# Two-block transformer on one core: the eight later conditioning chunks are reduced on GpSimd instead of TensorE

### What is the reference?

```python
def first_block(x, c, w_ada, b_ada, ...):          # x: 256 x 1024, all float32
    cond = jax.nn.silu(c)                          # 1 x 1024
    mod = cond @ w_ada[layer] + b_ada[layer]       # 1024 x 6144: 24 MB of weights
    sh_m, sc_m, g_m, sh_f, sc_f, g_f = [m[:, None, :] for m in jnp.split(mod, 6, axis=-1)]
    h = rms_norm(x, norm_mix[layer]) * (1.0 + sc_m) + sh_m
    x = x + g_m * hybrid_mixer(h, w_in[layer], ...)
    h = rms_norm(x, norm_ffn[layer]) * (1.0 + sc_f) + sh_f
    ...                                            # x + g_f * (32 experts, top 4, of h)
# then second_block: mixer with memory attention, and a second set of 32 experts
```

### What was edited?

The eight later chunks no longer go through TensorE's accumulation. GpSimd waits until the chunk has landed, multiplies it in its slot by the conditioning vector (broadcast along the columns), adds it up in three halving steps over the eight groups of rows, and writes the 128x512 remainder to one of two buffers (in `KMTo`, 512 columns each). The slot is free when GpSimd has done the last addition. TensorE then sums over the partitions with a matrix of ones: one matmul of 512 columns for p = 2 and 5, four of a single column for p = 3 and 4. VectorE's copies of these chunks are gone, and the output for p = 3 and 4 is read from four adjacent columns. The first four chunks stay as they were.

```diff
--- before.py
+++ after.py
@@ -220,7 +220,6 @@
     WR1, SK, SV, WAXo = A(8192, 8, 32), A(9216, 2, 128), A(9472, 2, 128), 9728
     WA, WX = A(WAXo, 4, 128), A(WAXo + 512, 4, 128)
     B2, CT = A(HT, 1024, part=(32, 64)), A(HT + 1024, 256, part=(32, 64))
-    MRG = [A(GMo + 128 * i, 128) for i in range(2)]
     DQ, DK, DV, SQ = (RG_(4, 1024 * i, 2, 512) for i in range(4))
     DQK = RG_(4, 0, 32, 64)
     SQT, SK2, KT2, OTK = RG_(4, 0, 4, 256), RG_(4, 1024, 2, 256), RG_(4, 1536, 2, 256), RG_(4, 3072, 2, 512)
@@ -297,6 +296,8 @@
     wkv = kpn(a["w_mem_kv_2"][0])
 
     LATE = {1: (2, 1), 5: (3, 0), 9: (3, 1)}
+    LATE_ADA = [("ada", p, h) for p in range(2, 6) for h in range(2)]
+    LATE_SUM = [A(KMTo + 512 * i, 512) for i in range(2)]
     LATE_BIAS = 14
     MEMORY = 21
     HALF = lambda h: slice(512 * h, 512 * h + 512)
@@ -312,7 +313,10 @@
             turn[lane] = k + 1
             i = lane[k % len(lane)]
             if held[i] is not None:
-                q.wait_ge(done, pe[("free",) + held[i]])
+                if held[i] not in LATE_ADA:
+                    q.wait_ge(done, pe[("free",) + held[i]])
+                if held[i] in LATE_ADA:
+                    q.wait_ge(s_pool, pool[("free",) + held[i]])
                 if held[i][0] in ("w1", "w2"):
                     q.wait_ge(s_px, px[("free",) + held[i]])
                     q.wait_ge(s_py, py[("free",) + held[i]])
@@ -526,14 +530,17 @@
 
     def tensor_ada_out(t, w, p, h, lane=ALL):
         b = w.claim("mod", p, h, lane=lane)
-        t.wait_ge(s_dve, dve["mr", p, h])
+        if p < 2:
+            t.wait_ge(s_dve, dve["mr", p, h])
+            pe["mod", p, h] = t(t.e.transpose(b[:, 0:128], MR[h], ident))
+            return
+        t.wait_ge(s_pool, pool["ada", p, h])
         if p in (2, 5):
+            ins = t.e.matmul(b[:, :], ones, LATE_SUM[h], start=True, stop=True)
+        else:
             for j in range(4):
-                ins = t.e.matmul(b[:, TB(j)], ident[:, 32 * j:32 * j + 1].to_broadcast([128, 128]),
-                                 (MR if p == 2 else MRG)[h], start=True, stop=True)
-            pe["mod", p, h] = t(ins)
-        else:
-            pe["mod", p, h] = t(t.e.transpose(b[:, 0:128], MR[h], ident))
+                ins = t.e.matmul(b[:, j:j + 1], LATE_SUM[h][:, TB(j)], ones[:, 0:1], start=True, stop=True)
+        pe["mod", p, h] = t(ins)
 
     def tensor_start(t, w):
         e = t.e
@@ -635,7 +642,6 @@
         proj_r(t, w, "skv", 256)
         for i in range(4):
             gate_half(t, w, 1, i)
-        tensor_ada(t, w, 2, 0)
         t.wait_ge(s_dve, dve["qkn"])
         turned(t, w, "qT", DQ, 4)
         turned(t, w, "kT", DK, 4)
@@ -683,8 +689,6 @@
                 values(s - 2)
             if s == 0:
                 tensor_ada_out(t, w, 2, 0, (7,))
-            if s in (1, 5, 9):
-                tensor_ada(t, w, *LATE[s], (7,))
             if s in (2, 6, 10):
                 tensor_ada_out(t, w, *LATE[s - 1], (7,))
 
@@ -703,14 +707,12 @@
             if blk == 1 and n == 2:
                 t.wait_ge(s_dve, dve["od"])
                 turned(t, w, "odT", OTK, 4)
-                tensor_ada(t, w, 4, 0)
 
     def tensor_out(t, w, blk):
         t.wait_ge(s_dve, dve["mg", blk])
         tensor_features(t, w, f"mt{blk}", MG)
         if blk == 1:
             tensor_ada_out(t, w, 4, 0)
-            tensor_ada(t, w, 4, 1)
         t.wait_ge(s_act, act["mt", blk])
         W = [RG_(w.weights("wo", blk, h), 0, 8, 512) for h in range(2)]
         for tb in range(2):
@@ -767,8 +769,6 @@
         if m == 1:
             tensor_rows(t, w, 0)
         tensor_turned(t, w, name, 1, XS)
-        if m == 1:
-            tensor_ada(t, w, 5, 0)
         t.wait_ge(s_dve, dve[name, 1])
         pe["rt", m, 1] = w.sums(b[:, 64:64 + n], [(HV[:, k, TB(1)], W[:, k, :]) for k in range(8)])
         if m == 1:
@@ -862,7 +862,6 @@
         t.wait_ge(s_act, act["rows", 1])
         for h in range(2):
             pe["hg", 1, 0, h] = gather_pair(t, w, w.claim("hg", 1, 0, h, lane=(4 + h,)), 0, h, range(4))
-        tensor_ada(t, w, 5, 1)
         t.wait_ge(s_dve, dve["flag", 1])
         t.wait_ge(s_b1, 16)
 
@@ -1526,7 +1525,7 @@
 
     def vector_ada(v, p, h):
         v.wait_ge(s_pe, pe["ada", p, h])
-        dve["mr", p, h] = v(v.own.tensor_copy((MRG if p == 5 else MR)[h], ps("ada", p, h)[:, 0:128]))
+        dve["mr", p, h] = v(v.own.tensor_copy(MR[h], ps("ada", p, h)[:, 0:128]))
         read["ada", p, h] = v.mark()
 
     def vector_ada_out(v, p, h):
@@ -1538,7 +1537,7 @@
             v(v.own.tensor_tensor(g, b[:, :], g, ALU.add))
         else:
             c = (p % 3) * 8 + 4 * h
-            v(v.own.tensor_tensor(mod[:, p // 3, c:c + 4], b[:, 0:128:32],
+            v(v.own.tensor_tensor(mod[:, p // 3, c:c + 4], b[:, 0:128:32] if p < 2 else b[:, 0:4],
                                   vcol("b_ada0" if p < 3 else "b_ada3", c, 4), ALU.add))
         read["mod", p, h] = v.mark()
 
@@ -1666,7 +1665,6 @@
         v(v.own.reciprocal(nrm[:, 0:52], nrm[:, 0:52]))
         v(v.own.tensor_tensor(DQK, DQK, bc(nrm[:, 0:32], 2, [128, 32, 64]), ALU.mult))
         dve["qkn"] = v(v.own.tensor_tensor(sq3, sq3, bc(nrm[:, 32:48], 2, [128, 16, 64]), ALU.mult))
-        vector_ada(v, 2, 0)
         v(v.own.tensor_tensor(sk3, sk3, bc(nrm[:, 48:52], 2, [128, 4, 64]), ALU.mult))
         turned_v(v, "qT", QT, 4, vcol("dqn"))
         turned_v(v, "kT", KT, 4, vcol("dkn"))
@@ -1717,8 +1715,6 @@
             recurrence(s)
             if s == 0:
                 vector_ada_out(v, 2, 0)
-            if s in (1, 5, 9):
-                vector_ada(v, *LATE[s])
             if s in (2, 6, 10):
                 vector_ada_out(v, *LATE[s - 1])
         dve["branch", 1, 2] = v.n
@@ -1731,11 +1727,9 @@
 
         def turn_od():
             dve["branch", 1, 1] = turned_v(v, "odT", ODT, 4, g8)
-            vector_ada(v, 4, 0)
 
         vector_merge(v, 1, "br", (0, 2, 1), turn_od)
         vector_ada_out(v, 4, 0)
-        vector_ada(v, 4, 1)
         vector_ada_out(v, 4, 1)
         vector_scale(v, A2, "norm_ffn", 1)
         for tb in range(2):
@@ -1871,7 +1865,6 @@
 
     def vector_moe1(v):
         features_block(v, "h2", 1, A2, mod[:, 1, 0:8])
-        vector_ada(v, 5, 0)
         v(v.own.memset(E, LOW))
         v.wait_ge(s_pe, pe["rt", 1, 1])
         v.wait_ge(s_b, got["b"])
@@ -1891,7 +1884,6 @@
         v(v.own.reciprocal(SM, SM))
         dve["cmb", 1] = v(v.own.tensor_tensor(CMB, CMB, bc(SM, 2, [128, 2, 32]), ALU.mult))
         vector_ranks(v, 1, 128)
-        vector_ada(v, 5, 1)
 
         def biases():
 
@@ -2731,6 +2723,18 @@
 
     def gpsimd(g):
         pool["wax"] = g(g.own.memset(A(WAXo, 1024), 0.0))
+        g.wait_ge(s_dve, dve["cb"])
+        for name in LATE_ADA:
+            _, p, h = name
+            W, total = RG_(slot[name], 0, 8, 512), LATE_SUM[h]
+            g.wait_ge(s_w[slot[name]], wts[name])
+            g(g.own.tensor_tensor(W, W, bc(cc, 2, [128, 8, 512]), ALU.mult))
+            for k in (4, 2):
+                g(g.own.tensor_tensor(W[:, 0:k, :], W[:, 0:k, :], W[:, k:2 * k, :], ALU.add))
+            if p > 2:
+                g.wait_ge(s_pe, pe["mod", p - 1, h])
+            n = g(g.own.tensor_tensor(total, W[:, 0, :], W[:, 1, :], ALU.add))
+            pool["ada", p, h] = pool[("free",) + name] = n
         g.wait_ge(s_dve, dve["x2", 1])
         pool["bd"] = g(g.own.memset(RG_(3, 2048, 2048), 0.0))
         g.wait_ge(s_act, act["sin"])
```

### Where does the old version spend its time?

How to read it: one execution, slowest core, us unless ns; L and a number is a source line. 1 busy time by engine, 2 the same in 40 slices (tenths; PEclk the granted TensorE clock), 3 DMA queues, 4 the chain that set the end, 5 groups by cost and what they waited for, 6 DMA issues and landing times. The chain is left out here.

```text
span 2167.0 us, 27723 instructions
## 1 busy us (share of the span) xinstructions
PE 1774.4 (82%) x11190; PEld 770.8 (36%) x11190; DVE 808.7 (37%) x1593; ACT 467.2 (22%) x1000; POOL 77.6 (4%) x96
## 2 busy tenths in 40 slices
PE   5999999899999997799777797599989855566556
PEld 4655445332333322233223232254544522222221
DVE  1145423432432444444433444588872200000001
ACT  1223302312221322322322332222410200000000
POOL 0000000000000000000000000084000000000000
PEclk8999998999999998899989899699999877877878
DMA  9544275998996999999999999534138399999997
GB/s 343 189 174 176 79 285 200 425 424 347 407 423 274 389 423 422 423 424 423 421 409 385 423 423 423 200 123 178 55 131 319 120 428 427 429 427 429 428 428 318
DMA packets 114826, 713.67 MB, mean 329 GB/s; under 512 B 16799, under 2 KB 21102, under 8 KB 69006
## 3 DMA queue, kind: packets, MB, share of 16 engines
q1 hardware_dynamic: 106208, 704.98, 79.6%
q10 hardware_dynamic: 8398, 5.47, 0.9%
HBM read 709.35 MB, written 1.07 MB: 328 GB/s over the span
## 5 line engine op out<-in xcount | busy, mean ns | idle before, releaser
L948 PE MATMUL ps<-ring,ar 128*32 128x512 f32 x3072 | 378.5, 635 | 18.9 <-DMA ring<-in_w 7.7
L502 PE MATMUL ps<-ring,ar 128*32 128x512 f32 x1184 | 198.8, 699 | 136.0 <-DMA ring<-in_w_gate 43.2
L495 PE MATMUL ps<-ring,ar 128*128 128x512 f32 (+2 forms) x528 | 219.2, 574 | 2.0 <-ACT ar L2355 1.4
L948 PEld LDWEIGHTS ps<-ring,ar 128*32 128x32 f32 x3072 | 96.5, 116 | 301.0 <-issue 283.4
L960 PE MATMUL ps<-ring,ar 128*32 128x512 f32 x1536 | 192.1, 624 | 8.0 <-DMA ring<-in_w 4.5
L1848 DVE TENSOR_TENSOR ar<-ps,ar 128x512 f32<-128x512 f32 x124 | 85.7, 691 | 289.2 <-PE ps L894 273.0
L495 PE MATMUL ps<-ar 128*128 128x128 f32 (+6 forms) x974 | 170.2, 329 | 14.1 <-ACT ar L2428 4.3
L593 PE MATMUL ps<-ring,ar 128*128 128x512 f32 x384 | 170.2, 594 | 0.0
L2518 ACT ACTIVATE ar<-ar 128x256 f32<-128x256 f32 x128 | 53.4, 417 | 450.3 <-DVE ar L1925 444.4
L495 PEld LDWEIGHTS ps<-ar 128*128 128x128 f32 (+3 forms) x974 | 133.7, 208 | 45.5 <-issue 35.2
L502 PE MATMUL ps<-ar 128*32 128x512 f32 x288 | 114.9, 713 | 36.8 <-DMA ring<-in_w_up 20.0
(11 more groups left out here) (412 smaller groups left out, 1611.9 us busy)
## 6 DMA issues: line engine op xcount, KB each, us to landing
ring<-in_w SPq DMA_DIRECT2D x192, 2048.0 KB, 21.4
ring<-in_w_gate SPq DMA_DIRECT2D x25, 2048.0 KB, 29.4
ring<-in_w_up SPq DMA_DIRECT2D x25, 2048.0 KB, 31.4
ring<-in_w_down SPq DMA_DIRECT2D x24, 2048.0 KB, 30.0
ring<-in_w_in SPq DMA_DIRECT2D x21, 2048.0 KB, 7.7
ring<-in_w_ada SPq DMA_DIRECT2D x12, 2048.0 KB, 10.1
ar<-in_w_up SPq DMA_DIRECT2D x7, 2048.0 KB, 29.7
ar<-in_w_gate SPq DMA_DIRECT2D x7, 2048.0 KB, 29.6
```

The lines of the kernel that those rows point to most:

```text
L495: ins = self.t.e.matmul(o, l, r, start=(i == 0), stop=(i == len(pairs) - 1))
L502: ins = self.t.e.matmul(b[32 * i:32 * i + 32, :], l, r, start=(k == 0), stop=(k == len(steps) - 1))
L948: ins = e.matmul(b[32 * s:32 * s + 32, :], rows_of(2 * c + p, n), W[:, p, HALF(s)], start=False, stop=(c == 3 and p == 1))
```

### How fast was the old version?

| stretch, us | what runs | PE busy | DVE busy | DMA busy share | granted TensorE clock |
|---|---|---|---|---|---|
| 40 to 140 | projections | 97.09 | 21.86 | 0.54 | 0.97 |
| 140 to 240 | projections, attention | 95.92 | 54.41 | 0.47 | 1.00 |
| 240 to 320 | attention, merge, output | 75.93 | 30.25 | 0.55 | 0.98 |
| 320 to 380 | output, routing, first expert | 55.10 | 22.70 | 0.56 | 0.89 |
| 640 to 700 | experts | 60.00 | 17.17 | 0.76 | 1.00 |
| 700 to 1300 | experts | 510.71 | 260.59 | 0.99 | 0.91 |
| whole span | | 1774.4 | 808.7 | | 0.903 |

### What happened to the run time?

Change in run time: +1.0%.

The changed kernel takes 2186.42 us (median of 4 runs, 2182.99 to 2191.78) against 2162.47 us before (median of 4 runs): ratio 1.0102, 95% interval 1.008 to 1.0124. It is slower by 24 us; 13 us less was forecast. The profiled execution has a span of 2190.0 us.

What follows compares the result with a forecast made beforehand. TensorE was taken to set the pace in the first dense stage; 4 x 1.95 + 3.48 + 1.95, about 13 us, off 2160 gave about 2147 us, range 2140 to 2158, with early-wait gains and VectorE slowing possibly cancelling.

Steps and rivals of the forecast that it cites:

- TensorE sets the pace up to the first expert: First dense stage: TensorE about 96% busy from 40 to 320 us, so matmuls taken off it there save time.
- a lead or lag there reaches the end: After the first dense stage: TensorE full while DMA idles (640 to 700 us), the lead passing through the ring to the end.
- GpSimd's speed, 17 to 19 us a chunk: Late chunks on GpSimd: 4096 elements multiplied and 3584 added a partition, estimated at 17 to 19 us a chunk.
- 340 to 348: Last four chunks: in a row on GpSimd from near 271 us, ending near 340 to 348 us, early enough for the expert stream.
- TensorE's savings, 13 us: Late chunks' matmuls taken off TensorE: 4 x 1.95 + 3.48 + 1.95, about 13 us; two chunks that hide waits counted as nothing.
- The four chunks ahead of the merge of the branches: Late chunks like the one at 177 us: 1.95 us each, where TensorE has next to no wait.
- The four from the merge on: Chunks at 293, 314, 350 and 369 us: 3.48 us for the first, nothing for two hiding waits, 1.95 us for the last.
- The new sums, counted at what the transposes cost: TensorE's new outputs for the late chunks: about the cost of the transposes before, so no net change.
- VectorE, slowed by GpSimd beside it, may take as much back: VectorE beside GpSimd: its slowing may cancel the 1 or 2 us gained from shorter early waits for weights.
- The rival named: GpSimd chunk of 30 us from sharing memory with VectorE: last slot freed near 391 us, kernel about 2172 us; slower 0.09.

### Why was the prediction wrong?

The main cause: a GpSimd instruction that reads SBUF, once it has begun, holds up VectorE's instructions with two operands in SBUF, and its copies and scalings from SBUF to SBUF, until it ends. The instructions that the change puts on GpSimd last 7.0, 4.5, about 2.3 and 1.3 us, and VectorE's work beside them consists largely of steps of 0.2 to 0.7 us on which TensorE waits. With GpSimd's arithmetic added to the kernel before, on idle memory and with nobody using it, for four of the eight late pieces of weights (chunks), the kernel took 16 us more (2179.86 against 2163.51). With the multiplications and halving additions left out of the changed kernel it took 2154.02 us. Between that and the changed kernel's 2186.42 lie 32 us, and this is the price of the holds, with the lower clock of TensorE behind them; the saving that stands against it is 9.5 us. In numbers of one instruction: a scaling of two elements, 0.17 us before, took 5.81 us and ended with GpSimd's multiplication.

The Trainium skill states this in "SBUF — State Buffer", section "Who interferes with whom": VectorE and GpSimd share one pair of ports, taken for a whole instruction; VectorE contends for it when it has two inputs in SBUF and GpSimd reads SBUF, or when it runs a copy or a scaling in a mode with two ports; whichever comes first has it and the other stands still. The rows read here agree: the 5.81 us end with GpSimd's instruction, the product that came 0.06 us ahead of GpSimd kept its 1.22 us, and beside memsets only the second kind was held (3.46 us for a scaling of two elements).

Point by point:

- That TensorE sets the pace up to the first expert, and that a lead or lag there reaches the end: right within what the traces resolve. From the first expert to the end it took 1795.7 us before and 1795.5 us after, and 1790 to 1798 us in the seven traces.
- GpSimd's speed, 17 to 19 us a chunk, estimated from its instructions late in the kernel: near enough, 16.3 us. The last slot was free at 366.4 us and not at 340 to 348, because TensorE, late by then, freed the slots for the chunks later; the first expert started at 394.5 us, so this cost nothing. The Trainium skill, "GPSIMD Engine Reference", section "Elementwise — side-by-side cycle accounting", gives 4497 ns for an addition of 2048 elements; the trace has 4.49 us.
- TensorE's savings, 13 us: 9.5 us measured, with GpSimd's multiplications and halving additions left out. The four chunks ahead of the merge of the branches were worth 8.0 us in the traces, for 7.8 counted. The four from the merge on were counted at 3.48 us (the fifth) and 1.95 us (the last), and they were worth nothing: from the merge to the first expert it took 109.2 us without them and 108.9 us with them. The 3.48 us were in part a low clock, which passed to what follows: a group of 32 matmuls took 15.62 us instead of 14.00, and the router's sums 3.62 instead of 2.87. The new sums, counted at what the transposes cost, took 0.95 us for 0.27, and matmuls of the routing waited 2.28 us instead of 0.24 for a PSUM bank that another owner now held, a side effect that the prediction does not have.
- "VectorE, slowed by GpSimd beside it, may take as much back", 1 or 2 us: this is the step that failed. The effect was named and its size had no source; it was 32 us. The average load of VectorE, 54% between 140 and 240 us before, says nothing of it: what counts is that its instructions stand in a chain with TensorE and ScalarE, one softmax step after the other, and that each of them can be held for the full length of a GpSimd instruction that is ten to forty times as long.
- The rival named, a GpSimd chunk of 30 us because VectorE slows it, had the two engines the wrong way round. GpSimd lost about 1 us on an instruction (8.03 instead of 7.02); VectorE lost up to 6.8 us (8.02 instead of 1.23).

What stays open is how the 32 us split between the waits themselves and the lower clock behind them: TensorE's granted clock was 0.93 instead of 1.00 between 120 and 276 us, and after waits of 3.98 and 9.79 us eight matmuls took 6.36 and 5.02 us instead of 3.60, but no run held the clock and left the waits. Which of the two engines comes first is decided by hundredths of a microsecond, as the product of 1024 elements shows, which was held in one trace (8.02 us) and not in the other (1.22 us); there is one trace of each kernel, so how often that changes between executions is not shown.

### What carries over to other kernels?

Before work is moved to GpSimd, look at what VectorE does beside it, instruction by instruction: whether it has two operands in SBUF, or copies and scales within SBUF, and whether another engine waits for the result. What counts is how often such an instruction meets one of GpSimd, and how long that one lasts, not the average load of either engine. Short GpSimd instructions shorten each hold but not their number: here GpSimd's instructions of up to 7 us cost 32 us, the same work in pieces of 512 elements 22 us, and for half of the chunks memsets cost 6 us where the arithmetic cost 16. To take out matmuls that stand next to TensorE's idle time can save less than they last: in these traces the clock of what follows was lower without them (15.62 us for 14.00). And where buffers are handed out in turn, work that is taken out changes who waits for whom: here it cost 2.0 us.

### What did the runs show of the hardware?

- VectorE instructions that read PSUM and at most one tensor of SBUF, reductions and reciprocals were not held beside GpSimd in any row read: the scaling of 256 elements out of PSUM took 0.483 to 0.485 us in every instance, with GpSimd's arithmetic beside it or not, and the reciprocal of two elements 0.165 to 0.166 us.
- A scaling of only two elements a partition is held as well, for 5.81 us behind arithmetic and 3.48 us behind a memset.
- The holds go both ways: a GpSimd multiplication that came 0.06 us behind a VectorE product of 1024 elements (1.22 us) took 8.03 us instead of 7.02.
- GpSimd's multiplication of 4096 elements with a broadcast column took 7.02 us, 1.7 ns an element; the addition of 2048 elements from two full operands took 4.49 us, 2.2 ns an element.
